# Sums over a head by two rounded products each, in a one-step RWKV-7 and attention decoder layer

## The chip, the cores and the metric

The kernel runs on one core of one Trainium2 chip. The metric is the device time of one execution in microseconds (us); smaller is better. A core has TensorE (PE in the profile, its weight loads PEld), VectorE (DVE), ScalarE (ACT), GpSimd (POOL) and SyncE (SP), each with its own list of instructions in a fixed order. They wait for each other by semaphores.

## What is computed

One layer for a prompt of 512 tokens and 8 sample tokens, 520 columns in all. The input is normalised and multiplied by one weight matrix; its output columns go to 16 RWKV-7 heads and 16 attention heads of 64 each; both results are gated, put together, multiplied by an output matrix and added to the input. The parts of the reference that matter here are the four sums over a head:

```python
kk = heads(k * k_k)
kk = kk / jnp.maximum(jnp.sqrt(jnp.sum(kk * kk, axis=-1, keepdims=True)), L2_EPS)
...
mean = jnp.mean(y, axis=-1, keepdims=True)
var = jnp.mean(jnp.square(y - mean), axis=-1, keepdims=True)
y = ((y - mean) * lax.rsqrt(var + GN_EPS)).reshape(B, T, D_RWKV) * gn_w + gn_b
y = y + (jnp.sum(rh * kh * r_k, axis=-1, keepdims=True) * vh).reshape(B, T, D_RWKV)
...
qn = rms_norm(q, q_norm) * (HEAD_DIM ** -0.5)
kn = rms_norm(ka, k_norm)
```

## The kernel before

Channels lie on the 128 partitions (two heads of 64, a "pair"), tokens in the columns. A prologue normalises and transposes the input. Then come eight RWKV pairs (`pair_a`), eight attention pairs (`pair_b`) and the output product. Every engine's part is written out as its own block of straight code: `block.tensor`, `block.scalar`, `block.vector`, `block.gpsimd`, `block.sync`.

The tile multiplications run through all of it. An fp32 product is made of three products of operands rounded to fp32r: `WH`·`XH`, `WH`·`XL` and `WL`·`XH`, where H is the rounded value and L the rest. A "unit" (`multiply_unit`, L483) is these three for one block of 128 rows, each as two halves of 260 columns, so six matmuls. The four output tiles of the next pair are 64 units. ScalarE rounds a half of the weights (`round_half`, L456), GpSimd subtracts to get its rest (`rest_half`, L466, four instructions), ScalarE copies a finished tile out of PSUM (`evacuate`, L491).

A pair's own work is a chain of short steps, and units of the next pair stand between them on TensorE. How many follow which step is a table, `BEHIND_A` for the RWKV pairs and `BEHIND_B` for the attention pairs. The other engines put their share of those units (rounding, rests, evacuation) behind the step of the same name. `Steps` numbers the steps, `a_pe`, `a_act`, `a_dve`, `a_pool` (and `b_...`) count them.

The beginning of an RWKV pair, as far as the change touches it:

- TensorE: LoRA products (L838), the key sum "kk" (L844, a block matrix `blk` of ones times the squares `KSQ`, plain fp32), three transpositions "tail" (L848), the bonus sum "bonus" (L854, `blk` times `T1` = r·k·r_k), six transpositions "vec" (L862), then the Gram matrices (L871).
- ScalarE: the squares `KSQ` (L1247), three sigmoids (L1250, L1251, L1254), a table load, the tail's copy (L1261), a weight half's rounding (L456), the exponentials `E1`, `E2` (L1265, L1266), the inverse norm (L1268, L1270), two small ones (L1271, L1272).
- VectorE: scans (L1633), `T1`, `KP` and the products (L1637, L1639, L1642), the log decays around each chunk's middle (L1646 to L1652), the key sum's copy from PSUM (L1656), then `AR`, `KTL`, `KK`, `AR` and `KKA` (L1660, L1663, L1665, L1668, L1669). The step "vec" waits for `KKA`; `E1` waits for L1652.
- GpSimd: a weight half's rest, the gate `GG` (L725), the next half's rest.

In an attention pair ScalarE squares `ZB` of the next pair (`squares`, L1372) behind the step "pwt", and TensorE adds the squares up at the beginning of the next pair (L1046, step "ssum", `blkmean` = ones / 64). The first attention pair's squares are made at the end of the last RWKV pair, ahead of `YSQ` (L1341). The group norm's mean and deviations (L1014, L1019) use `blkmean` too.

Of the kernel before, what the change touches and what calls it, by code (L numbers as in the profile page):

```python
# [61 lines left out]
def constants():  # L62
# [6 lines left out]
    out["blkmean"] = (p // HD == f // HD) / HD  # L69
# [96 lines left out]
BEHIND_A = {"lora": 4, "kk": 3, "tail": 5, "bonus": 4, "vec": 4, "g11": 1, "g21": 1, "tokb": 2, "nn23": 4, "dx2b": 2, "dx4b": 2,  # L166
# [38 lines left out]
def build(nc, x_prompt, x_sample, state_wkv, state_shift, cache_k, cache_v, norm_w, w_in, mu_shift,  # L205
# [19 lines left out]
    with ExitStack() as ctx:  # L225
# [16 lines left out]
        ARENA_N = 24660  # L242
# [4 lines left out]
        ident, blk, blkmean = ca["ident"], ca["blk"], ca["blkmean"]  # L247
# [21 lines left out]
        a_mix, b_sq = sem("a_token_shift"), sem("b_squares")  # L269
        o_ltail, o_tail, o_state, o_mix = sem("lora_tail_out"), sem("tail_out"), sem("state_out"), sem("mix_out")  # L270
# [40 lines left out]
        TAIL = aa.take(3, 128)  # L311
        VEC = aa.take(6, 128)
# [4 lines left out]
        SGW, SSM, RN = aa.take(TT), aa.take(TT), aa.take(TT)  # L317
        LS, LC = aa.take(T), aa.take(NC, C + 1)
        E1, E2 = aa.take(NC, C + 1), aa.take(NC, C + 1)
        KP, KK, KKA, T1 = aa.take(TT), aa.take(TT), aa.take(TT), aa.take(TT)  # L320
        KSQ = KKA
# [24 lines left out]
        SQ, LN, RNB = ba.take(2, TT), ba.take(2, TT), ba.take(2, TT)  # L346
        MIXB = ba.take(TT)
        ba.pos = max(ba.pos, mixo_end)
        KTOK = ba.take(QB, 128)
        SKV = ba.take(2, 128)  # L350
        QN = ba.take(TT)
        KN, GGB = ba.take(TT), ba.take(TT)
# [6 lines left out]
        SS_, SP_, SPN = ba.take(NS), ba.take(NS), ba.take(NS)  # L359
# [22 lines left out]
        PE_A = Steps(["lora", "kk", "tail", "bonus", "vec", *GRAMS, "tokb", "tokk", "tokv", "nn23",  # L382
# [5 lines left out]
        ACT_A = Steps(["ksq", "sgw", "sga", "sgg", "tail", "e1", "e2", "ln", "rn", "g", "dcs", "vec",  # L388
# [30 lines left out]
        span_a, span_b = spread(BEHIND_A, PE_A.names), spread(BEHIND_B, PE_B.names)  # L419
# [282 lines left out]
        def _(pool):  # L702
# [16 lines left out]
            def pair_a(i, g, ahead=True):  # L719
                def feed(name):  # L720
                    pool_feed(pool, span_a, g, name, ahead)

                feed("lora")
                pool.wait_ge(a_act, ACT_A.at(i, "sgg"))
                pool.tensor_tensor(GG, GG, Z[:, 3, 1:TT + 1], ALU.mult).then_inc(a_pool, POOL_A.one("gate"))  # L725
                for name in ("kk", "tail", "bonus", "vec", *GRAMS):
                    feed(name)
                pool.wait_ge(a_dve, DVE_A.at(i, "bt"))
# [47 lines left out]
        def _(pe):  # L776
# [47 lines left out]
            def pair_a(i, g):  # L824
# [26 lines left out]
                pe.wait_ge(a_dve, DVE_A.at(i, "prod"))  # L851
                pe.wait_ge(a_act, ACT_A.at(i, "tail"))
                for hf in range(2):
                    mm = pe.matmul(HB[:, 2 + hf, 0:HT], blk, T1[:, hf * HT:(hf + 1) * HT], start=True, stop=True)  # L854
                mm.then_inc(a_pe, PE_A.one("bonus"))
                fill("bonus")

# [6 lines left out]
                fill("vec")  # L864

# [167 lines left out]
            def pair_b(i, g, span, last_one=False):  # L1033
# [8 lines left out]
                pe.wait_ge(b_sq, i + 1)  # L1042
                pe.wait_ge(b_dve, DVE_B.start(i))
                for j in range(2):
                    for hf in range(2):
                        mm = pe.matmul(HB[:, 2 * j + hf, 0:HT], blkmean, SQ[:, j, hf * HT:(hf + 1) * HT],  # L1046
                                       start=True, stop=True)
# [124 lines left out]
        def _(act):  # L1172
# [65 lines left out]
            act.wait_ge(o_ltail, 32)  # L1238

            def pair_a(i, g, z_next, then_b=False):  # L1240
# [6 lines left out]
                act.activation(KSQ, M3[:, 1], ACT.Square, scale=P_["k_k"]).then_inc(a_act, ACT_A.one("ksq"))  # L1247
# [6 lines left out]
                act.activation(GG, Z[:, 3, 1:TT + 1], ACT.Sigmoid).then_inc(a_act, ACT_A.one("sgg"))  # L1254
                if not isinstance(i, int) or i > 0:
# [16 lines left out]
                act.activation(DCS, SGW[:, T:TT], ACT.Exp, scale=-DEC).then_inc(a_act, ACT_A.one("dcs"))  # L1272
                act.wait_ge(a_act, ACT_A.at(i, "tail"))
# [3 lines left out]
                feed("bonus")  # L1277
# [85 lines left out]
            def squares(i):  # L1363
# [17 lines left out]
            def pair_b(i, g, span, fills=True):  # L1381
# [574 lines left out]
```

## Time and profile before

| | |
|---|---|
| median of 3 runs | 1474.96 us (1473.85 to 1478.24) |
| span of the profiled execution, first to last instruction | 1471.8 us |
| time of that execution beside its span | not given by the page |
| granted TensorE clock, mean | 0.997 |
| busy: TensorE, VectorE, ScalarE, GpSimd | 1432.0, 691.5, 514.4, 579.4 us |
| of TensorE's span busy | 97% |
| RWKV pairs | about 100 to 815 us, one every 88.5 us |
| attention pairs | about 815 to 1281 us |

The page gives busy times of each engine and the chain of work that ended last, followed back from the end. The timeline lists instructions of an engine in order of time; neighbours of one line are merged (xcount). A matmul's duration contains its way through the array, so successive matmuls overlap, and what a matmul takes from the next is read from the distance of two starts. One fp32 matmul leaves two records, a rounded one leaves one.

### The profile page before, as it was taken

How to read it: one execution, taken by the hardware profiler on the slowest of the kernel's cores; microseconds unless marked ns; L12 is line 12 of the kernel's file. 1: busy time of each engine (PE TensorE's matmuls, PEld its weight loads, DVE VectorE, ACT ScalarE, POOL GpSimd, SP SyncE). 2: the span in 40 equal slices, each digit the busy share in tenths (PEclk: the TensorE clock that was granted, in tenths of full speed). 3: DMA queues.
4: the chain of work that ended last, by engine and by line, in shares of the span. 5: the costliest groups of instructions: out<-in, count | busy, mean ns of one | idle time of the engine just before them, and what ended most of it. 6: DMA issues, size and time to landing. Idle time of an engine off the chain costs nothing.

```text
span 1471.8 us, 34271 instructions
## 1 busy us (share of the span) xinstructions
PE 1432.0 (97%) x14670; PEld 1344.3 (91%) x14670; DVE 691.5 (47%) x1447; ACT 514.4 (35%) x856; POOL 579.4 (39%) x740
## 2 busy tenths in 40 slices
PE   4999999999999999999999999999999999899998
PEld 4998999999999899999999999989999899699998
DVE  7117475664847557475664435343353444500000
ACT  6233242422514233242422544434444343322221
POOL 6353241422424134241422434434344443954442
PEclk9999999999999999999999999999999999999999
DMA  5333131311313113131311853735537375345361
GB/s 198 84 91 89 35 94 37 82 53 45 89 38 84 44 45 104 26 98 38 83 52 38 204 134 90 166 94 144 129 95 166 93 170 127 131 130 158 102 165 45
DMA packets 252084, 143.08 MB, mean 97 GB/s; under 512 B 12109, under 2 KB 245006, under 8 KB 251406
## 3 DMA queue, kind: packets, MB, share of 16 engines
q1 hardware_dynamic: 228316, 125.90, 33.6%
q10 hardware_dynamic: 23618, 15.00, 3.5%
q8 instruction: 116, 1.90, 0.5%
q14 instruction: 34, 0.28, 0.1%
HBM read 125.36 MB, written 15.45 MB: 96 GB/s over the span
## 4 chain that ended last, share of the span: by engine, by line
PE 85%; DVE 4%; POOL 3%; ACT 1%; issue 1%; ACTq 0%; DVEq 0%; POOLq 0%
PE acc L483 57%; PE head_banks L929 3%; PE head_banks L934 3%; PE head_banks L919 2%; PE head_banks L871 2%; PE head_banks L1077 1%; PE head_banks L1097 1%; POOL XL L764 1%; PE head_banks L997 1%; PE head_banks L1090 1%; PE head_banks L1046 1%; PE head_banks L986 1%; PE head_banks L838 1%; PE head_banks L967 1%; PE head_banks L886 1%
## 5 line engine op out<-in xcount | busy, mean ns | idle before, releaser
L466 POOL TENSOR_TENSOR WL<-WR,WH 128x256 fp32r<-128x256 f32 (+1 forms) x656 | 507.1, 804 | 858.9 <-ACT WH L456 838.5
L483 PE MATMUL acc<-XH,WH 128*128 128x260 f32 (+1 forms) x2624 | 569.4, 298 | 9.5 <-POOL WL L466 6.9
L483 PE MATMUL acc<-XH,WL 128*128 128x260 f32 (+1 forms) x2624 | 528.5, 283 | 0.0
L483 PE MATMUL acc<-XL,WH 128*128 128x260 f32 (+1 forms) x2624 | 527.7, 283 | 0.0
L483 PEld LDWEIGHTS acc<-XH,WH 128*128 128x128 f32 (+1 forms) x2624 | 404.6, 188 | 39.9 <-issue 28.7
L483 PEld LDWEIGHTS acc<-XL,WH 128*128 128x128 f32 (+1 forms) x2624 | 404.3, 188 | 0.0
L483 PEld LDWEIGHTS acc<-XH,WL 128*128 128x128 f32 (+1 forms) x2624 | 403.7, 188 | 0.0
L456 ACT ACTIVATE WH<-WR 128x1024 fp32r<-128x1024 f32 (+1 forms) x164 | 171.5, 1048 | 121.9 <-PE acc L483 114.6
L491 ACT ACTIVATE AREN<-acc 128x520 f32<-128x520 f32 (+1 forms) x82 | 49.4, 603 | 362.1 <-PE acc L483 354.8
L1929 DVE TENSOR_TENSOR AREN<-head_banks,AREN 128x512 f32<-128x512 f32 x16 | 11.1, 692 | 169.1 <-PE head_banks L1148 169.1
L1723 DVE TENSOR_TENSOR AREN<-AREN,head_banks 128x128 f32<-128x128 f32 x160 | 46.3, 289 | 33.3 <-PE head_banks L929 19.0
L1460 ACT ACTIVATE AREN<-head_banks 128x128 f32<-128x128 f32 (+3 forms) x64 | 28.1, 438 | 96.6 <-PE head_banks L1090 96.2
L1717 DVE TENSOR_TENSOR AREN<-head_banks,CA 128x256 f32<-128x256 f32 x80 | 34.0, 425 | 50.8 <-PE head_banks L919 49.8
L929 PE MATMUL head_banks<-AREN 64*64 64x32 f32 x1280 | 52.8, 219 | 3.7 <-DVE AREN L1717 3.7
L1680 DVE TENSOR_TENSOR AREN<-head_banks,CA 128x512 f32<-128x512 f32 x64 | 40.5, 685 | 30.9 <-PE head_banks L871 30.9
L934 PE MATMUL head_banks<-AREN 64*64 64x32 f32 x1280 | 53.3, 219 | 0.0
L1857 DVE CUSTOM_DVE_ANT_0 AREN<-head_banks,AREN 128x128 f32<-128x128 f32 (+3 forms) x64 | 30.7, 487 | 47.7 <-PE head_banks L1077 47.7
L929 PEld LDWEIGHTS head_banks<-AREN 64*64 64x64 f32 x1280 | 46.2, 135 | 7.2 <-issue 6.3
L1870 DVE CUSTOM_DVE_ANT_0 AREN<-AREN 128x128 f32<-128x128 f32 (+3 forms) x64 | 41.3, 645 | 19.8 <-ACT AREN L1449 19.4
L919 PE MATMUL head_banks<-AREN 64*64 64x64 f32 x1280 | 49.2, 221 | 0.0
L919 PEld LDWEIGHTS head_banks<-AREN 64*64 64x64 f32 x1280 | 42.7, 134 | 4.8
L934 PEld LDWEIGHTS head_banks<-AREN 64*64 64x64 f32 x1280 | 46.5, 135 | 0.1
(238 smaller groups left out, 1597.5 us busy)
## 6 DMA issues: line engine op xcount, KB each, us to landing
WR<-in_w_in SPq DMA_DIRECT2D x128, 512.0 KB, 4.1
WR<-in_w_out SPq DMA_DIRECT2D x32, 512.0 KB, 6.9
out<-AREN ACTq DMA_DIRECT2D x32, 256.0 KB, 3.2
AREN<-in_cache_k_win SPq DMA_DIRECT2D x16, 384.0 KB, 8.0
AREN<-in_cache_v_win SPq DMA_DIRECT2D x16, 384.0 KB, 8.9
mix_scratch<-AREN ACTq DMA_DIRECT2D x16, 260.0 KB, 4.2
AREN<-in_x_prompt SPq DMA_DIRECT2D x4, 1024.0 KB, 7.6
AREN<-in_cache_k_win SPq DMA_DIRECT2D x8, 512.0 KB, 6.9
```

The lines of the kernel that those rows point to most:

```text
L456: act.activation(WH[:, place, :, 0:M], WR[:, k % 4, :, 0:M], ACT.Copy).then_inc(s_hi, 1)
L466: rest = pool.tensor_tensor(WL[:, place, j:j + 2, 0:M], WR[:, k % 4, j:j + 2, 0:M], WH[:, place, j:j + 2, 0:M].bitcast(F32), ALU.subtract)
L483: mm = pe.matmul(acc[0:M, hf, 0:HT], w[:, (4 * g + k) % 3, j, 0:M], x[:, kt, hf * HT:(hf + 1) * HT], start=(kt == 0 and n == 0), stop=(kt ...
L491: act.activation(dst, ACC[t % 2][0:M, :, 0:HT], ACT.Copy).then_inc(s_evac, 1)
L919: mm = pe.matmul(HB[k, bank, (q % 4) * 64:(q % 4 + 1) * 64], NN[k, q, k], XT[k, q, :], start=True, stop=True)
L929: mm = pe.matmul(HB[k, bank_y, (q % 4) * 32:(q % 4 + 1) * 32], X[k, q, :], half_of(QT[k, q, :], l, 1), start=True, stop=True)
L934: mm = pe.matmul(HB[k, bank_x, (q % 4) * 32:(q % 4 + 1) * 32], QT[k, q, :], half_of(X[k, q, :], l, 0), start=True, stop=True)
L1680: dve.tensor_tensor(GR[:, c, 4 * h:4 * h + 4, :].rearrange("p (s k) t -> p s k t", s=2), HB[:, bank, :].rearrange("p (s k t) -> p s k t", ...
L1717: dve.tensor_tensor(QT[:, four(h), :], HB[:, bank, 0:256].rearrange("p (q t) -> p q t", q=4), bc(ca[f"lev{l}t"], 4), ALU.mult).then_inc(a_ ...
L1723: dve.tensor_tensor(part, part, HB[:, bank, 0:128].rearrange("p (q n m) -> p q n m", q=4, m=2 ** l), ALU.subtract).then_inc(a_dve, DVE_A.o ...
L1857: dve.tensor_tensor_reduce(out=SC2[:, j % 2, 0:n], in0=HB[:, j % 2, 0:n], in1=BTB[:, h, T - n:T], scale=-1.0, scalar=3e38, op0=ALU.add, op ...
L1870: dve.tensor_tensor_reduce(out=PP[:, j % 2, 0:n], in0=EE[:, j % 2, 0:n], in1=cb["mult"][:, T - n:T], scale=1.0, scalar=0.0, op0=ALU.mult, ...
```

## The change

The key sum, the bonus sum and the attention squares are no longer plain fp32 products. Their right-hand side is rounded to fp32r (`GH`), the rest is subtracted (`GLO`), and two rounded products with the block matrix, itself kept as fp32r (`BLKR`, `MEANR`), are added up in PSUM. ScalarE makes `GH`, GpSimd makes `GLO`. Mean and deviations keep fp32 products, with `MEANR` read as fp32. To find room, buffers are laid over each other, which adds waits on transfers (`o_tail`). The bonus sum is moved behind "vec", a step "kka" that only holds units is put ahead of "vec", and the table `BEHIND_A` is written anew; the units between the LoRA products and the Gram matrices remain 20.

```diff
-BEHIND_A = {"lora": 4, "kk": 3, "tail": 5, "bonus": 4, "vec": 4, "g11": 1, "g21": 1, "tokb": 2, "nn23": 4, "dx2b": 2, "dx4b": 2,
+BEHIND_A = {"lora": 7, "tail": 8, "kka": 2, "vec": 1, "bonus": 2, "g11": 1, "g21": 1, "tokb": 2, "nn23": 4, "dx2b": 2, "dx4b": 2,
...
+        def group_sums(pe, weights, slot, bank):
+
+            for hf in range(2):
+                for n, x in enumerate((GH, GLO)):
+                    mm = pe.matmul(HB[:, bank + hf, 0:HT], weights[:, :], x[:, slot, hf * HT:(hf + 1) * HT],
+                                   start=(n == 0), stop=(n == 1))
+            return mm
...
                 feed("lora")
+                pool.wait_ge(a_ksq, i + 1)
+                pool.tensor_tensor(GLO[:, 0, :], KSQ, GH[:, 0, :].bitcast(F32), ALU.subtract).then_inc(a_krest, 1)
                 pool.wait_ge(a_act, ACT_A.at(i, "sgg"))
                 pool.tensor_tensor(GG, GG, Z[:, 3, 1:TT + 1], ALU.mult).then_inc(a_pool, POOL_A.one("gate"))
-                for name in ("kk", "tail", "bonus", "vec", *GRAMS):
+                for name in ("kk", "tail", "kka"):
                     feed(name)
+                pool.wait_ge(a_act, ACT_A.at(i, "ph"))
+                pool.tensor_tensor(GLO[:, 1, :], T1, GH[:, 1, :].bitcast(F32), ALU.subtract).then_inc(a_prest, 1)
+                for name in ("vec", "bonus", *GRAMS):
+                    feed(name)
...
+            def square_rests(i):
+                for j in range(2):
+                    pool.wait_ge(b_sq, 2 * i + j + 1)
+                    rest = pool.tensor_tensor(GLO[:, j, :], SQ[:, j, :], GH[:, j, :].bitcast(F32), ALU.subtract)
+                rest.then_inc(b_srest, 1)
...
             pair_a(PAIRS - 1, group_b(0))
+            square_rests(0)
...
+                    if name == "pwt" and i < PAIRS - 1:
+                        square_rests(i + 1)
...
-                for hf in range(2):
-                    mm = pe.matmul(HB[:, hf, 0:HT], blk, KSQ[:, hf * HT:(hf + 1) * HT], start=True, stop=True)
-                mm.then_inc(a_pe, PE_A.one("kk"))
+                pe.wait_ge(a_krest, i + 1)
+                group_sums(pe, BLKR, 0, 0).then_inc(a_pe, PE_A.one("kk"))
...
+                pe.wait_ge(a_act, ACT_A.at(i, "tail"))
+                pe.wait_ge(a_prest, i + 1)
+                group_sums(pe, BLKR, 1, 2).then_inc(a_pe, PE_A.one("bonus"))
+                fill("bonus")
...
-                pe.wait_ge(b_sq, i + 1)
+                pe.wait_ge(b_srest, i + 1)
...
+                    mm = group_sums(pe, MEANR, j, 2 * j)
...
                 act.activation(GG, Z[:, 3, 1:TT + 1], ACT.Sigmoid).then_inc(a_act, ACT_A.one("sgg"))
+                act.activation(GH[:, 0, :], M3[:, 1], ACT.Square, scale=P_["k_k"]).then_inc(a_ksq, 1)
...
                 act.activation(DCS, SGW[:, T:TT], ACT.Exp, scale=-DEC).then_inc(a_act, ACT_A.one("dcs"))
+                act.activation(GH[:, 1, :], T1, ACT.Copy).then_inc(a_act, ACT_A.one("ph"))
...
                 if then_b:
                     squares(0)
+                    high_squares()
...
+            def high_squares():
+
+                for j in range(2):
+                    act.activation(GH[:, j, :], ZB[:, j, :], ACT.Square).then_inc(b_sq, 1)
```

**GpSimd, beginning of an RWKV pair.** `WL` is a weight half's rest, L725 and L748 are the gate. Before:

```order
L466 TENSOR_TENSOR WL<-WR,WH 128x256 x3
L725 TENSOR_TENSOR AREN<-AREN 128x520 [waits a_act]
L466 TENSOR_TENSOR WL<-WR,WH 128x256 [waits half_multiplied,half_rounded,w_landed3]
L466 TENSOR_TENSOR WL<-WR,WH 128x256 x3
L466 TENSOR_TENSOR WL<-WR,WH 128x256 [waits half_multiplied,half_rounded,w_landed0]
```

Now:

```order
L479 TENSOR_TENSOR WL<-WR,WH 128x256 x3
L746 TENSOR_TENSOR GLO<-AREN,GH 128x520 [waits a_key_squares]
L748 TENSOR_TENSOR AREN<-AREN 128x520 [waits a_act]
L479 TENSOR_TENSOR WL<-WR,WH 128x256 [waits half_multiplied,half_rounded,w_landed3]
L479 TENSOR_TENSOR WL<-WR,WH 128x256 x3
L752 TENSOR_TENSOR GLO<-AREN,GH 128x520 [waits a_act]
L479 TENSOR_TENSOR WL<-WR,WH 128x256 [waits half_multiplied,half_rounded,w_landed0]
```

The rest of the key squares (L746) stands ahead of the gate, that of the bonus products (L752) between the rests of two weight halves.

**TensorE, the same pair, around "vec" (L862, now L892).** Before:

```order
L854 MATMUL head_banks<-AREN,CA 128x260
...
L483 MATMUL acc<-XH,WL 128x260 x2
L862 MATMUL head_banks<-CA,AREN 8x128 [waits a_act,a_dve]
L862 MATMUL head_banks<-CA,AREN 8x128 x5
L483 MATMUL acc<-XH,WH 128x260 [waits tile_evacuated,half_rest]
```

Now:

```order
L496 MATMUL acc<-XH,WL 128x260 x2
L892 MATMUL head_banks<-CA,AREN 8x128 [waits a_act,a_dve]
L892 MATMUL head_banks<-CA,AREN 8x128 x5
L496 MATMUL acc<-XH,WH 128x260 x2
L496 MATMUL acc<-XL,WH 128x260 x2
L496 MATMUL acc<-XH,WL 128x260 x2
L513 MATMUL head_banks<-GH,BLKR 128x260 [waits a_product_rests,a_act]
L513 MATMUL head_banks<-GLO,BLKR 128x260
```

The bonus sum stood four units ahead of "vec"; it now stands one unit behind it, and waits for GpSimd.

**GpSimd, from the last RWKV pair to the first attention pair.** L746 before and L783 now are the attention bias. Before:

```order
L466 TENSOR_TENSOR WL<-WR,WH 128x256 [waits half_multiplied,half_rounded,w_landed1]
L466 TENSOR_TENSOR WL<-WR,WH 128x256 x3
L466 TENSOR_TENSOR WL<-WR,WH 128x256 [waits half_multiplied,half_rounded,w_landed2]
L466 TENSOR_TENSOR WL<-WR,WH 128x256 x3
L746 TENSOR_SCALAR AREN<-AREN 128x512 [waits b_dve,const_b_landed]
```

Now:

```order
L479 TENSOR_TENSOR WL<-WR,WH 128x256 x3
L764 TENSOR_TENSOR GLO<-AREN,GH 128x520 [waits b_squares] x2
L479 TENSOR_TENSOR WL<-WR,WH 128x256 [waits half_multiplied,half_rounded,w_landed2]
L479 TENSOR_TENSOR WL<-WR,WH 128x256 x3
L783 TENSOR_SCALAR AREN<-AREN 128x512 [waits b_dve,const_b_landed]
```

The rests of the first attention squares (L764) come behind the last weight half of the RWKV stage, and the first sum waits for them.

## Rows read from the trace of the kernel before

**Rows 1.** Page, chain that ended last, shares of the span: by engine, by line
```profile
PE 85%; DVE 4%; POOL 3%; ACT 1%; issue 1%; ACTq 0%; DVEq 0%; POOLq 0%
PE acc L483 57%; PE head_banks L929 3%; PE head_banks L934 3%; PE head_banks L919 2%; PE head_banks L871 2%; PE head_banks L1077 1%; PE head_banks L1097 1%; POOL XL L764 1%; PE head_banks L997 1%; PE head_banks L1090 1%; PE head_banks L1046 1%; PE head_banks L986 1%; PE head_banks L838 1%; PE head_banks L967 1%; PE head_banks L886 1%
```

**Rows 2.** Timeline, TensorE, third RWKV pair: start us, us, line, op, out<-in, xcount
```profile
288.80 0.41 PE L483 MATMUL acc<-XH,WL 128*128 128x260 f32 x2
289.05 1.04 PE L844 MATMUL head_banks<-AREN,CA 128*128 128x260 f32 x4
289.73 0.59 PE L483 MATMUL acc<-XH,WH 128*128 128x260 f32 x2
290.16 0.40 PE L483 MATMUL acc<-XL,WH 128*128 128x260 f32 x2
```

**Rows 3.** Timeline, TensorE, same pair, into and behind the vec step
```profile
299.54 0.40 PE L483 MATMUL acc<-XH,WL 128*128 128x260 f32 x2
299.99 0.82 PE L862 MATMUL head_banks<-CA,AREN 128*8 128x128 f32 x6
...
303.59 2.00 PE L871 MATMUL head_banks<-AREN 64*128 64x256 f32 x16
```

**Rows 4.** Timeline, VectorE, same pair, from k's factor to KKA
```profile
290.34 1.27 DVE L1637 TENSOR_SCALAR AREN<-AREN 128x520 f32<-128x520 f32 x1
291.64 0.70 DVE L1639 SCALAR_TENSOR_TENSOR AREN<-AREN 128x520 f32<-128x520 f32 x1
...
293.92 0.15 DVE L1652 TENSOR_TENSOR AREN<-AREN 128x3 f32<-128x3 f32 x1
...
295.01 0.87 DVE L1660 TENSOR_TENSOR AREN<-AREN 128x512 f32<-128x512 f32 x1 [0.32 <-ACT AREN L1265]
295.80 1.22 DVE L1663 TENSOR_TENSOR AREN<-AREN 128x512 f32<-128x512 f32 x1
296.94 1.23 DVE L1665 SCALAR_TENSOR_TENSOR AREN<-AREN 128x520 f32<-128x520 f32 x1
298.21 1.11 DVE L1668 TENSOR_TENSOR AREN<-AREN 128x512 f32<-128x512 f32 x1
299.24 0.69 DVE L1669 TENSOR_TENSOR AREN<-AREN 128x520 f32<-128x520 f32 x1
```

**Rows 5.** Timeline, GpSimd, same pair; brackets: idle before, what ended it
```profile
290.09 1.22 POOL L725 TENSOR_TENSOR AREN<-AREN 128x520 f32<-128x520 f32 x1
294.58 4.19 POOL L466 TENSOR_TENSOR WL<-WR,WH 128x256 fp32r<-128x256 f32 x4 [3.27 <-ACT WH L456]
```

**Rows 6.** By source line, L1665 and L764: ns min/median/max, first and last start
```profile
L1665 DVE SCALAR_TENSOR_TENSOR AREN<-AREN x8: 747/1229/1234, 120.6 to 739.5; 128x520 f32<-128x520 f32 x8
...
L764 POOL TENSOR_TENSOR XL<-XL,XH x16: 1278/1298/1357, 1251.8 to 1291.8; 128x520 fp32r<-128x520 f32 x16
```

**Rows 7.** Timeline, TensorE, second attention pair, sum of squares
```profile
876.92 1.92 PE L1046 MATMUL head_banks<-AREN,CA 128*128 128x260 f32 x8
878.49 0.60 PE L483 MATMUL acc<-XH,WH 128*128 128x260 f32 x2
878.92 0.40 PE L483 MATMUL acc<-XL,WH 128*128 128x260 f32 x2
```

**Rows 8.** Timeline, ScalarE, third RWKV pair
```profile
287.81 0.65 ACT L1254 ACTIVATE AREN<-AREN 128x520 f32<-128x520 f32 x1
...
295.40 0.63 ACT L1268 ACTIVATE AREN<-AREN 128x520 f32<-128x520 f32 x1
...
296.79 0.19 ACT L1272 ACTIVATE AREN<-AREN 128x8 f32<-128x8 f32 x1
```

**Rows 9.** Timeline, ScalarE, GpSimd, TensorE, end of RWKV stage
```profile
809.78 0.64 ACT L1341 ACTIVATE AREN<-AREN 128x520 f32<-128x520 f32 x1 [0.36 <-DVE AREN L1784]
...
811.50 3.31 POOL L466 TENSOR_TENSOR WL<-WR,WH 128x256 fp32r<-128x256 f32 x4 [8.53 <-ACT WH L456]
...
815.45 1.92 PE L1046 MATMUL head_banks<-AREN,CA 128*128 128x260 f32 x8
```

More of the change, by code:

```diff
@@ L241, in build @@
         BIAS = sb("BIAS", [128, 3])
-        ARENA_N = 24660
+        GH = sb("GH", [128, 2, TT], F32R)
+        GLO = sb("GLO", [128, 2, TT], F32R)
+        BLKR = sb("BLKR", [128, 128], F32R)
+        MEANR = sb("MEANR", [128, 128], F32R)
+        ARENA_N = 22488
         AREN = sb("AREN", [128, ARENA_N])
@@ L310, in build @@
         ST = aa.take(128)
-        TAIL = aa.take(3, 128)
-        VEC = aa.take(6, 128)
+        TAIL = U[:, 0:3, :]
         RV = aa.take(6, HD)
@@ L316, in build @@
         early = aa.pos
-        SGW, SSM, RN = aa.take(TT), aa.take(TT), aa.take(TT)
-        LS, LC = aa.take(T), aa.take(NC, C + 1)
+        SSM = aa.take(TT)
+        RN = SSM
+        LS = AREN[:, aa.pos:aa.pos + T]
         E1, E2 = aa.take(NC, C + 1), aa.take(NC, C + 1)
         KP, KK, KKA, T1 = aa.take(TT), aa.take(TT), aa.take(TT), aa.take(TT)
+        VEC = AREN[:, aa.pos:aa.pos + 768].rearrange("p (a b) -> p a b", a=6)
+        LC, SGW = aa.take(NC, C + 1), aa.take(TT)
         KSQ = KKA
@@ L345, in build @@
         ba.pos = m3_at
-        SQ, LN, RNB = ba.take(2, TT), ba.take(2, TT), ba.take(2, TT)
-        MIXB = ba.take(TT)
-        ba.pos = max(ba.pos, mixo_end)
+        SP_ = AREN[:, ba.pos:ba.pos + NS]
+        SQ = ba.take(2, TT)
+        LN = RNB = SQ
         KTOK = ba.take(QB, 128)
         SKV = ba.take(2, 128)
-        QN = ba.take(TT)
-        KN, GGB = ba.take(TT), ba.take(TT)
+        QN, KN = ba.take(TT), ba.take(TT)
+        assert ba.pos <= mixo_end - TT
+        ba.pos = mixo_end - TT
+        MIXB = ba.take(TT)
+        GGB = ba.take(TT)
         VTOK = ba.take(QB, 128)
@@ L358, in build @@
         BTS = ba.take(NS)
-        SS_, SP_, SPN = ba.take(NS), ba.take(NS), ba.take(NS)
+        SS_ = ba.take(NS)
+        SPN = SP_
         SE = SS_
@@ L381, in build @@
         last = LEVELS - 1
-        PE_A = Steps(["lora", "kk", "tail", "bonus", "vec", *GRAMS, "tokb", "tokk", "tokv", "nn23",
+        PE_A = Steps(["lora", "kk", "tail", "vec", "bonus", *GRAMS, "tokb", "tokk", "tokv", "nn23",
                       *[x for l in LV if l < last
@@ L387, in build @@
                       f"y{NC - 1}", "st", "mean", "var"])
-        ACT_A = Steps(["ksq", "sgw", "sga", "sgg", "tail", "e1", "e2", "ln", "rn", "g", "dcs", "vec",
+        ACT_A = Steps(["sgw", "sga", "sgg", "tail", "e1", "e2", "ln", "rn", "g", "dcs", "ph", "vec",
                        "nn01", "tokb", "tokk", "tokv", "nn23",
@@ L850, in pair_a @@
                 fill("tail")
[L851 to L856, printed above, removed]
+                fill("kka")
                 pe.wait_ge(a_dve, DVE_A.at(i, "kka"))
@@ L1246, in pair_a @@
                 act.wait_ge(a_mix, DVE_M.at(i, "mix"))
-                act.activation(KSQ, M3[:, 1], ACT.Square, scale=P_["k_k"]).then_inc(a_act, ACT_A.one("ksq"))
+                act.activation(KSQ, M3[:, 1], ACT.Square, scale=P_["k_k"])
                 feed("lora")
@@ L1276, in pair_a @@
                 act.dma_start(tails(shift_s), TAIL[1:NB + 1, :, :]).then_inc(o_tail, 16)
-                feed("bonus")
+                feed("kka")
                 act.wait_ge(a_pe, PE_A.at(i, "vec"))
@@ L1284, in pair_a @@
                     act.dma_start(vec_d[i][:, h], VEC[0:NB, :, HD * h:HD * (h + 1)]).then_inc(o_vec, 16)
+                feed("bonus")
                 for name in GRAMS:
@@ L1316, in pair_a @@
                     feed(s)
+                act.wait_ge(o_tail, done(1, i, 32))
                 for c in range(NC):
@@ L1369, in squares @@
                     act.wait_ge(a_dve, DVE_A.at(PAIRS - 1, "bon"))
-                    act.wait_ge(a_pe, PE_A.at(PAIRS - 1, "vec"))
+                    act.wait_ge(a_pe, PE_A.at(PAIRS - 1, "bonus"))
                 for j in range(2):
-                    sq = act.activation(SQ[:, j, :], ZB[:, j, :], ACT.Square)
-                sq.then_inc(b_sq, 1)
+                    act.activation(SQ[:, j, :], ZB[:, j, :], ACT.Square)
+            def high_squares():
+                for j in range(2):
+                    act.activation(GH[:, j, :], ZB[:, j, :], ACT.Square).then_inc(b_sq, 1)
             pair_a(0, group_a(1), next_a(0))
```

17 lines of the change are left out of this document (11 added, 6 removed).

## Prediction

> **What bounds the kernel now.** I read the page's chain first, then the timeline of one RWKV pair engine by engine. In the chain TensorE holds 85% and the tile multiplications alone 57% [rows 1]: the kernel ends when TensorE has got through its list, and time leaves only if TensorE has less to do, or waits less. So two things are to be seen: what the replaced sums cost there, and where TensorE is waited into.
>
> A key sum (two fp32 products of 260 columns) starts at 289.05, the next tile unit at 289.73, and that unit's second pair of products at 290.16 [rows 2]. Between rounded products a pair takes 288.80 to 289.05, so 0.25, or 0.12 each. The 0.43 after the key sum is 0.18 too long: the fp32 products are still running out. Two fp32 products thus cost 0.68 + 0.18 = 0.86 us.
>
> The place to wait is the transposition of the per-token vectors (step "vec", L862). TensorE's last pair before it starts at 299.54, so it is free at about 299.79; L862 starts at 299.99 [rows 3], just after VectorE's product KKA (L1669) ends at 299.24 + 0.69 = 299.93 [rows 4]. VectorE is already last here, by 0.2 us. TensorE coming earlier to this step gains nothing, and every delay of VectorE's chain lands on TensorE whole.
>
> **What VectorE's chain is sensitive to.** GpSimd's gate (L725) runs 290.09 to 291.31 [rows 5]; VectorE's L1637 starts at 290.34 and ends at 291.61, 0.3 after the gate. GpSimd's four rests of a weight half (L466) run 294.58 to 298.77, and in that time L1663, L1665 and L1668 take 1.22, 1.23 and 1.11; outside, L1639 and L1669 take 0.70 and 0.69 [rows 4]. The eight L1665 of the trace take 0.75 at the least and 1.23 in the median [rows 6]. So an operation on two SBUF tensors on one of the two engines stands until the other's is through, and they take turns. The Trainium skill (SBUF — State Buffer, "Who interferes with whom") states this as a lock held for the whole instruction, the second to issue being fully blocked; the rows agree, with a little overlap at the ends.
>
> **The change, part by part**, in the times of this same pair.
>
> *Products.* Two fp32 products become four rounded ones: 4 x 0.12 = 0.48 for 0.86, a gain of 0.38 per sum. In an attention pair four fp32 products take 876.92 to 878.49, and the next pair of products is late by the same 0.18 [rows 7]: 1.75, against 8 x 0.12 = 0.96, a gain of 0.79. Eight such pairs: -6.3 us. Their new squares and rests have cover there: the squares are issued after the step "pwt", and 3 + 2 + 8 tile units of six products, 0.72 each, lie between that step and the next sum, 9.4 us; so I cost them at nothing, except in the first pair (below). If that cover went, each would cost up to two rests of 1.3 us.
>
> *RWKV pair, first collision.* The rest of the key squares takes the gate's place on GpSimd at 290.09; its input is ready, since the new ScalarE squares follow L1254 (ends 288.46) by about 0.7 [rows 8]. GpSimd's subtractions of 520 columns to a rounded tensor (L764) take 1.28 at the least [rows 6]; so 290.27 (the scan before it lets go) to 291.55. L1637 then ends at 291.84. Only now comes the gate, to about 292.74, and L1639, which ran free in 0.70, stands behind it and ends at 293.30 instead of 292.34: +0.96. If the rest took only the gate's 1.22 it would be some 0.9; if the two blocked each other end to end, 1.22.
>
> *The weight rests.* Their stream starts at 294.58 as before: ScalarE's L456 waits for the first unit after the tail, and TensorE comes there at the same time (seven units instead of four and three, a shorter sum, and about 0.4 of waiting at the key sum for its rest at 291.55). Before, the four slots held up L1660, L1663, L1665 and L1668 by 0.2 + 0.5 + 0.5 + 0.4 = 1.6. Now VectorE is 0.96 late, and the small operations up to L1652 (was done at 294.07) fall into the first two slots, so that L1652 ends at about 296.1; E1 on ScalarE waits for it, 296.15 to 296.77; L1660 and L1663 follow behind the last slot, 298.0 and 298.6; ScalarE's L1268 and L1270 come 1.8 later and L1665 ends at about 299.4 instead of 298.17: +1.2.
>
> *Second collision.* The rounding of the bonus products is the last of ScalarE's series behind L1272: L1272 ended at 296.98 [rows 8], now about 298.7, plus 0.6 for the rounding, so GpSimd gets the rest of the products at 299.4. That is when L1668 starts. L1668 to 300.1, the rest to 301.24, then L1669 to 301.79, against 299.93: +1.86. L862 starts at about 301.85; TensorE, which starts the ten units between the tail and L862 at about 292.4, would be there at 299.6, and waits 2.2 us where it waited 0.2.
>
> *Behind L862.* Before, 299.99 to 303.59 with four units [rows 3]. Now three of them and the bonus sum of 0.48 in the place of one unit of 0.72: -0.24. The rest of the products (301.24) is there before TensorE asks for it (303.2).
>
> *A pair in sum:* +1.86 - 0.24 = +1.6; eight pairs +12.9 us. Unknown is how the turns fall. Low end: only one of the two collisions is paid, +0.9 - 0.24 = +0.66, eight times +5.3. High end: both at full length, 1.22 + 1.28 - 0.24 = +2.26, +18. By the Trainium skill's lock taken to the letter it would be this high end. I take the value from the turns, because rows 4 show them.
>
> *First attention pair.* Two more ScalarE squares (0.6 each step) stand ahead of YSQ (L1341, 809.78) and so ahead of the rounding of the next weight half; GpSimd's L466 moves from 811.50 to about 812.1, takes turns with the output operations of VectorE until about 815.4, and only then come two rests of 1.28 and one VectorE turn: 818.8. TensorE is at the sum at 815.45 [rows 9], and nothing else is left for it: +3.4. Between 0 (the rests go first) and 4.5.
>
> *Rest.* Two copies of 128 columns at the start, 0.3 us at the most; the buffers laid over each other add waits on transfers that ended tens of microseconds before: nothing. The tail's group is moved behind the key sum and does the same work.
>
> **Sum.** +12.9 - 6.3 + 3.4 = +10.0 on the span of 1471.8: 1481.8. The page gives the span alone; the median of the runs, 1474.96, lies 3.2 above it. So 1484.9 us, slower by 0.7%. A measurement of this kernel can tell about 0.3%, 4.4 us, from no change.
>
> **Rivals.**
> - *VectorE's chain keeps its length* (chance 0.24): the two rests slip into gaps. For it: GpSimd is idle 291.31 to 294.58 and after 298.77 [rows 5]. Against: the gate is queued right behind the first rest, and ScalarE's series ends just when L1668 and L1669 run. Then eight times -0.24, and -6.3, with up to +3.4: -8.2 to -4.8, 1466.8 to 1470.2, faster. It decides at L1669: up to 299.6 TensorE does not wait at all, and each 0.1 later costs 0.8 us in all. Had L1669 come even 0.5 earlier, the whole of 16 x 0.38 + 6.3 = 12.4 us would be gained, 1462.6; nothing in the diff makes VectorE earlier.
> - *One collision is paid* (0.20): the second rest comes after L1669, because ScalarE is later still, or L1639 slips in ahead of the gate. +5.3 - 6.3 + 3.4 = +2.4: 1477.4, no change that can be told.
> - *Four rounded products take as long as the two fp32 ones* (0.02): the change does not do what it says. Then the attention pairs gain nothing, the part behind L862 is 0.14 longer instead of 0.24 shorter, and 8 x 2.0 + 3.4 = +19.4 gives 1494.4. Against it: the tile units beside them are the same products of the same size, at 0.12 [rows 2].
>
> **How the numbers follow.** Forecast 0.54, with a range of its own from 8 x 0.9 (a pair's term between one collision and two) - 6.3 + 0 = +0.9 to +18 - 6.3 + 4.5 = +16.2, that is 1475.9 to 1491.2; 0.02 of it lies within 4.4 us. The first rival lies below 1470.5 whole, the second inside 4.4 us, the third above. So faster 0.24, same 0.20 + 0.02 = 0.22, slower 0.52 + 0.02 = 0.54. The range for 8 in 10 takes in most of the first rival and the forecast up to its upper end: 1466.5 to 1491.5.
>
> **What would show it.** Right: in each RWKV pair VectorE's `KP` (L1639 before, L1686 now) at about 1.4 us instead of 0.70, KKA's end some 1.9 later relative to the LoRA products, and idle TensorE time of about 2 us before the vec transposition, over 16 us in the list of waits, released by VectorE; once some 3 us before the first attention sum, released by GpSimd; four products of 0.12 per sum. Wrong: if the vec step waits under 0.5 us per pair, or if `KP` stays at 0.70, the collisions are not there and the time falls by the products' gain.

## The result and the profile after

The changed kernel takes 1482.13 us (median of 8 runs, 1479.78 to 1484.9), the kernel before beside it 1475.15 us (8 runs, 1473.45 to 1478.6). The ratio is 1.0043, with a 95% interval of 1.0032 to 1.0054: slower by about 0.4%, where 0.7% was forecast. The profiled execution has a span of 1479.9 us (forecast 1481.8; before 1471.8) and takes 1482.02 us.

TensorE is busy 1425.8 us instead of 1432.0, so it has less to do, and is later all the same. The list of waits on TensorE (engine, tensor, line, what released it: us in all, times, longest) says where:

```profile
PE head_banks L892 <- DVE AREN L1715: 10.6, 7, 1.6
...
PE head_banks L513 <- POOL GLO L764: 2.9, 1, 2.9
PE head_banks L513 <- POOL GLO L746: 2.8, 1, 2.8
```

L892 is the vec step, L1715 `KKA`: the wait that was forecast. The first attention sum's wait (L764) was forecast too, the one for a rest of key squares (L746) was not: 0.4 in each pair was counted there, not 2.8 in the first.

**Products.** In the third RWKV pair the changed TensorE's timeline reads so (columns as in [rows 2]; LoRA products, key sum, tail, vec step, bonus sum):

```profile
287.31 1.92 PE L875 MATMUL head_banks<-AREN 96*128 96x260 f32 x8
...
294.39 0.36 PE L513 MATMUL head_banks<-GH,BLKR 128*128 128x260 f32 x1
294.59 0.28 PE L513 MATMUL head_banks<-GLO,BLKR 128*128 128x260 f32 x1
...
302.22 0.40 PE L496 MATMUL acc<-XH,WL 128*128 128x260 f32 x2
304.13 0.82 PE L892 MATMUL head_banks<-CA,AREN 128*8 128x128 f32 x6 [1.51 <-DVE AREN L1715]
...
305.50 0.28 PE L513 MATMUL head_banks<-GH,BLKR 128*128 128x260 f32 x1
...
305.98 0.40 PE L496 MATMUL acc<-XH,WH 128*128 128x260 f32 x2
```

The bonus sum takes 305.50 to 305.98, so 0.48: four products of 0.12. Answering to [rows 7], eight products of an attention sum take 890.15 to 891.12, 0.97:

```profile
890.15 0.28 PE L513 MATMUL head_banks<-GH,MEANR 128*128 128x260 f32 x1
...
891.12 0.40 PE L496 MATMUL acc<-XH,WH 128*128 128x260 f32 x2
```

From one attention sum to the next it is 60.71 us instead of 61.50 (third pair on): 0.79 less, the figure of the forecast.

**VectorE's chain.** To lay this pair over the one before, take 2.92 off every time after: the LoRA products start at 287.31, and before at 284.39, by the same timeline of the kernel before:

```profile
284.39 1.92 PE L838 MATMUL head_banks<-AREN 96*128 96x260 f32 x8
```

VectorE after, from k's factor to `KKA`; it answers to [rows 4]:

```profile
293.26 1.27 DVE L1683 TENSOR_SCALAR AREN<-AREN 128x520 f32<-128x520 f32 x1
294.57 1.49 DVE L1685 SCALAR_TENSOR_TENSOR AREN<-AREN 128x520 f32<-128x520 f32 x1
...
297.63 0.55 DVE L1698 TENSOR_TENSOR AREN<-AREN 128x3 f32<-128x3 f32 x1
298.11 0.69 DVE L1702 TENSOR_SCALAR AREN<-head_banks 128x520 f32<-128x520 f32 x1
298.89 1.23 DVE L1706 TENSOR_TENSOR AREN<-AREN 128x512 f32<-128x512 f32 x1
300.04 1.23 DVE L1709 TENSOR_TENSOR AREN<-AREN 128x512 f32<-128x512 f32 x1
301.20 0.75 DVE L1711 SCALAR_TENSOR_TENSOR AREN<-AREN 128x520 f32<-128x520 f32 x1
301.98 1.48 DVE L1714 TENSOR_TENSOR AREN<-AREN 128x512 f32<-128x512 f32 x1
303.38 0.69 DVE L1715 TENSOR_TENSOR AREN<-AREN 128x520 f32<-128x520 f32 x1
```

GpSimd in the same stretch: rest of the key squares, gate, weight half's rests, rest of the products. It answers to [rows 5]:

```profile
293.02 1.22 POOL L746 TENSOR_TENSOR GLO<-AREN,GH 128x520 fp32r<-128x520 f32 x1
294.21 1.29 POOL L748 TENSOR_TENSOR AREN<-AREN 128x520 f32<-128x520 f32 x1
297.43 3.29 POOL L479 TENSOR_TENSOR WL<-WR,WH 128x256 fp32r<-128x256 f32 x4 [1.94 <-ACT WH L469]
301.48 1.43 POOL L752 TENSOR_TENSOR GLO<-AREN,GH 128x520 fp32r<-128x520 f32 x1 [0.76 <-ACT GH L1310]
```

Read the two together. `KP` (L1685) starts 0.36 after the gate and takes 1.49 instead of 0.70: it stands until the gate (to 295.50) is through. L1698, three columns, is held 0.4 by the first weight rest. L1702 reads PSUM and runs free beside the second. L1706 and L1709 are held by the third and fourth. The rest of the products starts at 301.48, ahead of L1714, and holds that one (1.48 instead of 1.11); L1715 is free again. The delay against before, 2.92 taken off: 0.80 at `KP`'s end, 1.19 at L1698's, 0.86 at L1711's, 1.22 at `KKA`'s.

From the first LoRA product to the vec step ("LoRA to vec" below) it is thus 16.82 us instead of 15.59 (+1.23), from vec to the Gram matrices 3.39 instead of 3.61 (-0.22): +1.0 per pair.

**First attention sum.** GpSimd, then TensorE, answering to [rows 9]:

```profile
821.25 3.29 POOL L479 TENSOR_TENSOR WL<-WR,WH 128x256 fp32r<-128x256 f32 x4 [9.08 <-ACT WH L469]
...
824.50 3.08 POOL L764 TENSOR_TENSOR GLO<-AREN,GH 128x520 fp32r<-128x520 f32 x2
```

```profile
824.58 0.40 PE L496 MATMUL acc<-XH,WL 128*128 128x260 f32 x2
827.85 0.36 PE L513 MATMUL head_banks<-GH,MEANR 128*128 128x260 f32 x1 [2.87 <-POOL GLO L764]
```

**What nobody had counted: the clock behind a long wait.** Stretches of the changed kernel (us, each engine's busy time with its count, granted clock, DMA share, GB/s): the two waits, and what follows each. Granted 0.50 is the 1.2 GHz level, 1.00 the 2.4 GHz level.

```profile
111.90:114.70 2.80, 0.04 (x1) 0.03 (x1) 2.80 (x4) 1.78 (x2) 2.80 (x4) 1.00 0.58 163
116.00:119.00 3.00, 3.00 (x16) 3.00 (x16) 2.83 (x8) 2.19 (x4) 0.92 (x2) 0.50 0.22 65
...
825.10:827.80 2.70, 0.00 (x0) 0.00 (x0) 1.70 (x4) 0.52 (x1) 2.49 (x2) 1.00 1.13 255
829.40:832.40 3.00, 3.00 (x16) 3.00 (x15) 0.63 (x1) 2.97 (x5) 0.00 (x0) 0.50 1.15 272
```

In the kernel before, the same place of the first pair is at the 2.4 GHz level, with 26 matmul records in 3 us instead of 16:

```profile
116.00:119.00 3.00, 3.00 (x26) 2.91 (x24) 2.87 (x7) 2.08 (x4) 2.17 (x4) 1.00 0.22 65
```

Each such stretch is 3.41 us long. The first attention pair takes 62.30 instead of the 60.71 of its neighbours, so there it costs 1.6 us.

The span grows from 1471.76 to 1479.94, by sections: start -0.3, first RWKV pair +1.9, second +1.3, the next five +5.3, from the eighth to the first attention sum +4.2, first attention pair +0.8 (-0.8 for the products, +1.6 for the clock), the other six -4.7, the end -0.3.

### The profile page after: what moved, and what is told of

It is laid out like the page before. It is cut to its first block and busy times, and to the rows that moved or that the text cites. A ratio compares the mean times of both kernels' runs of the same rounds, so it can differ in the third digit from the quotient of the medians.

```text
span 1479.9 us, 34362 instructions
## 1 busy us (share of the span) xinstructions
PE 1425.8 (96%) x14670; PEld 1340.3 (91%) x14670; DVE 706.2 (48%) x1447; ACT 532.9 (36%) x890; POOL 614.0 (41%) x772
```

## Experiments

The theory: GpSimd's two new rests collide with VectorE's chain at two places, and what the chain loses is what TensorE waits at vec. A first rival: the two collisions act by themselves and add up. A second: the new ScalarE work (a square, a rounding) makes the chain late, not GpSimd. The first four kernels were timed beside 20 runs of the kernel before (median 1475.99).

### The gate behind the rest of the products

```diff
-                pool.wait_ge(a_act, ACT_A.at(i, "sgg"))
-                pool.tensor_tensor(GG, GG, Z[:, 3, 1:TT + 1], ALU.mult).then_inc(a_pool, POOL_A.one("gate"))
                 for name in ("kk", "tail", "kka"):
                     feed(name)
                 pool.wait_ge(a_act, ACT_A.at(i, "ph"))
                 pool.tensor_tensor(GLO[:, 1, :], ...
+                pool.wait_ge(a_act, ACT_A.at(i, "sgg"))
+                pool.tensor_tensor(GG, GG, Z[:, 3, 1:TT + 1], ALU.mult).then_inc(a_pool, POOL_A.one("gate"))
```

> The changed kernel with GpSimd's gate moved from behind the rest of the key squares to behind the rest of the bonus products; nothing else. From the first LoRA product to the vec transposition the changed kernel takes 16.82 us, the kernel before 15.59. Theory (VectorE and GpSimd take turns on SBUF, the last one decides): KP runs free again in 0.70 instead of 1.49, but the four weight rests then fall on L1706, L1709, L1711 and L1714 and the rest of the products on KKA, so KKA comes only 0.2 earlier: 16.6, and 1480.5 us (0.2 x 8 less than 1482.1). Rival 1 (each collision costs its own length and they add up): 0.79 earlier, 16.0, and 1475.8 us. Rival 2 (the delay comes from ScalarE's two new roundings or from the table of units, not from GpSimd): 16.8, 1482.1 us, KP's time without effect.

Measured: 1480.99 us (1477.98 to 1483.28), ratio 1.0029 (1.0012 to 1.0045); LoRA to vec 16.46. VectorE in the third pair:

```profile
294.12 0.70 DVE L1685 SCALAR_TENSOR_TENSOR AREN<-AREN 128x520 f32<-128x520 f32 x1
...
301.65 1.60 DVE L1715 TENSOR_TENSOR AREN<-AREN 128x520 f32<-128x520 f32 x1
```

`KP` is back at 0.70, as it must be if the gate held it. But only 0.36 of the 0.79 arrives at vec: the chain, earlier again, meets all four weight rests, as before the change, and the rest of the products now holds `KKA`, 1.60 instead of 0.69.

### The rest of the products behind KKA

```diff
                 pool.wait_ge(a_act, ACT_A.at(i, "ph"))
+                pool.wait_ge(a_dve, DVE_A.at(i, "kka"))
                 pool.tensor_tensor(GLO[:, 1, :], ...
```

> The changed kernel with one wait more: GpSimd takes the rest of the bonus products only when KKA is done. Theory: L1714 runs in 0.69 instead of 1.48, KKA comes 0.8 earlier, 16.0 us from LoRA to vec; the rest is then ready only about 0.45 after TensorE asks for it one unit behind vec, so a pair gains 0.35, 2.7 us in all: 1479.4. Rival 1 (adding up): the same here, 16.0. Rival 2 (ScalarE or the table): 16.8, and the bonus sum's wait on top, 1485 or more.

Measured: 1480.42 us (1478.66 to 1483.0), ratio 1.0032 (1.0022 to 1.0042); LoRA to vec 16.05, vec to the Gram matrices 3.87. TensorE in the third pair:

```profile
302.81 0.82 PE L893 MATMUL head_banks<-CA,AREN 128*8 128x128 f32 x6 [0.71 <-DVE AREN L1716]
...
304.60 0.36 PE L513 MATMUL head_banks<-GH,BLKR 128*128 128x260 f32 x1 [0.25 <-ACT AREN L1318]
```

The vec step waits 0.71 instead of 1.51. The bonus sum, one unit behind, now comes before its rest: 0.48 of the 0.77 gained are lost again there. The row names ScalarE's copy of the vectors (L1318), but on ScalarE the sum waits only for an earlier step, the tail's copy; the rest on GpSimd runs from 303.19 to 304.45, and in the next kernel the same 0.25 is put down to it.

### Both moves

The two edits together.

> Both moves together. Theory: no GpSimd subtraction but the weight rests meets VectorE's chain to KKA: 15.6 us from LoRA to vec, as before the change, so 1.05 less for both than the 0.2 + 0.8 alone; TensorE waits about 0.45 at the bonus sum, so a pair gains 0.8, 6.4 us in all: 1475.7. Rival 1: 15.2 (0.79 + 0.8 off). Rival 2: 16.8, no gain.

Measured: 1476.34 us (1473.92 to 1485.2), ratio 1.0005 (0.9988 to 1.0021); LoRA to vec 15.54, vec to the Gram matrices 3.87. With neither collision the chain has the length of the kernel before (15.59), although every new square, rounding and rest is still made. The vec step waits 0.21:

```profile
285.73 1.92 PE L876 MATMUL head_banks<-AREN 96*128 96x260 f32 x8
...
301.27 0.82 PE L893 MATMUL head_banks<-CA,AREN 128*8 128x128 f32 x6 [0.21 <-DVE AREN L1716]
```

So in the steady pairs it is the place of GpSimd's instructions, and not ScalarE's work or the table of units, that made the chain late. The first pair is still longer than before (LoRA to the Gram matrices 22.73 against 21.12). The moves do not add up: 0.36 and 0.77 alone, 1.28 together.

### No rests

The products with `GLO` and GpSimd's subtractions are left out, so the sums lack what rounding took away; the waits go to ScalarE's rounded values instead.

```diff
-                for n, x in enumerate((GH, GLO)):
-                    mm = pe.matmul(HB[:, bank + hf, 0:HT], weights[:, :], x[:, slot, ...
+                mm = pe.matmul(HB[:, bank + hf, 0:HT], weights[:, :], GH[:, slot, ...
...
-                pool.tensor_tensor(GLO[:, 0, :], KSQ, ...
...
-                pool.tensor_tensor(GLO[:, 1, :], T1, ...
...
-            square_rests(0)
```

> GpSimd's new subtractions are taken out, and with them the products with GLO: each sum is the product of the rounded squares or products alone, the rest is left out of the result. ScalarE's roundings, the table of units and the order of the steps stay. Theory: KKA comes as before the change, 15.6 us from LoRA to vec; behind vec three units and 0.24 instead of four units, so 0.5 less per pair than before, 4.0 in all; the attention sums take 0.48 instead of 1.75, 10.2 in all; no wait ahead of the first attention sum: 1475.2 - 14.2 = 1461. Rival 2 (ScalarE's roundings or the table delay KKA): still 16.8, the RWKV pairs 0.7 longer than before, 1471.

Measured: 1465.62 us (1463.45 to 1466.58), ratio 0.9925 (0.9909 to 0.9941); LoRA to vec 15.26. ScalarE's new work is all there, and the chain is shorter than before the change: the rival with ScalarE falls. In its trace one middle pair is 3.5 us longer at the lower clock (below). The first pair too is 4.0 longer than the forecast has it, from LoRA to the Gram matrices: there TensorE waits 3.3 at vec, for VectorE, and 6.83 us at the lower clock follow. The other seven pairs, with chains 0.3 shorter than forecast, give 2 back. Together these roughly account for what 1465.6 lies above the 1461 expected.

### The sums as fp32 products again

From here on beside 13 runs of the kernel before (median 1474.43).

```diff
-                for n, x in enumerate((GH, GLO)):
-                    mm = pe.matmul(HB[:, bank + hf, 0:HT], weights[:, :], x[:, slot, ...
+                mm = pe.matmul(HB[:, bank + hf, 0:HT], weights, slot[:, hf * HT:(hf + 1) * HT], start=True, stop=True)
...
-                group_sums(pe, BLKR, 0, 0).then_inc(a_pe, PE_A.one("kk"))
+                group_sums(pe, blk, KSQ, 0).then_inc(a_pe, PE_A.one("kk"))
```

and the same for the bonus and attention sums; one wait of GpSimd behind the rest of the products is moved from `bt` to `bon`.

> The three sums are plain fp32 products again, as in the kernel before; roundings, rests, waits, buffers and the order of all steps stay as in the changed kernel. This prices the products alone. Theory (two fp32 products 0.86 us, four rounded ones 0.48): a key sum and a bonus sum are 0.38 longer each, but only the bonus sum, which stands behind the vec step, shows in the time, because TensorE waits for VectorE at vec in any case: the pair from vec to the Gram matrices 3.39 + 0.38 = 3.77, LoRA to vec unchanged at 16.8; attention period 60.71 + 0.79 = 61.50; in sum 8 x 0.38 + 8 x 0.79 = +9.4 on the changed kernel, about 1491.5. Rival (rounded products cost what fp32 ones do, and the attention pairs became shorter through the new order): 1482, attention period 60.7.

Measured: 1495.91 us (1492.85 to 1498.16), ratio 1.0144 (1.013 to 1.0158); vec to the Gram matrices 3.78, LoRA to vec 16.91, attention sums 61.49 apart. So 0.39 per bonus sum and 0.78 per attention sum, as expected, and the rounded products do pay. The key sum's share shows, against the expectation, by 0.09: the tail comes later, and with it the weight rests, by 0.4, so that the rest of the products meets `KKA` (1.60) and not the product before it. Against 1482.13 the whole is 4 us more than these terms give; 3.0 of it are one middle pair at the lower clock.

### The first attention rests early, twice

```diff
                 for name in PE_A.names[PE_A.index["tokb"]:]:
+                    if name == "mean" and i == PAIRS - 1:
+                        square_rests(0)
                     feed(name)
...
             pair_a(PAIRS - 1, group_b(0))
-            square_rests(0)
```

> The rests of the first attention squares are put ahead of the rests of GpSimd's last weight halves in the last RWKV pair; all else as in the changed kernel. Theory: TensorE's wait of 2.9 us at the first attention sum goes, and with it the stretch of 3.4 us at the lower clock that follows it and cost 1.6 us there (first attention pair 62.3 instead of 60.7): about -4.5, 1477.6. Rival 1 (the stretch at the lower clock comes anyway, wherever the wait is): -2.9, 1479.2. Rival 2 (the weight half that now comes 2.6 us later on GpSimd is waited for in its place): no gain, 1482.

Measured: 1480.05 us (1478.72 to 1482.9, 5 runs), ratio 1.0041 (1.0028 to 1.0054). The wait and the stretch at the lower clock behind it are gone in the trace, and the way from the eighth pair's Gram matrices to the second attention sum is 4.6 us shorter (130.2 instead of 134.8), but the time shows little of it: a stretch at the lower clock in a middle pair takes 3.0 back. So the same kernel was run again, beside the changed kernel itself and 17 runs of the kernel before (median 1475.18).

> The changed kernel itself once more, beside the next run, so that the two are compared on the same chip. It also tells which stretches at the lower clock belong to the program: if they follow from its waits, they stand at the same places as before (about 24 us, 116 us behind the first key sum's wait, 829 us behind the first attention sum's wait, 1263 us); if they fall by chance, others come and go. Expected 1482, span 1480.

> The first attention rests put early, once more. In its first trace the last RWKV pair and the first attention sum were 4.6 us shorter, as the theory wants, but one pair in the middle (at 521 us) had a stretch of 6.8 us at the lower clock that cost 3.0 us, and the first key sum's stretch was twice as long; the median gained nothing that can be told. Theory: those stretches are not this kernel's but fall in some executions of every version; then the ratio to the changed kernel beside it is 1477.5 / 1482 = 0.997, and the stretch at 521 us is absent or elsewhere. Rival: the earlier rests bring it, and it stands at 521 us again, with no gain: 1.000.

Measured: the changed kernel 1486.29 us (1481.69 to 1487.53), ratio 1.0061 (1.0044 to 1.0078); with early rests 1478.82 us (1477.34 to 1481.92), ratio 1.0025 (1.0015 to 1.0035). Beside each other the early rests gain 7.5 us, but this is not the price of the move: 3.0 of it fall in a middle pair at the lower clock, which only the changed kernel's trace has this time. The section from the eighth Gram matrices to the second attention sum is 4.5 to 4.6 us shorter in both pairs of traces. The changed kernel's stretches near 24, 116 and 1263 us and behind the first attention sum's wait are there again (23.7, 115.9, 1269.6, 832.7); the one at 163.7 is new. GpSimd and TensorE of the second trace:

```profile
819.31 2.17 POOL L766 TENSOR_TENSOR GLO<-AREN,GH 128x520 fp32r<-128x520 f32 x2 [7.02 <-ACT GH L1419]
```

```profile
824.68 0.40 PE L496 MATMUL acc<-XH,WL 128*128 128x260 f32 x2
824.92 0.28 PE L513 MATMUL head_banks<-GH,MEANR 128*128 128x260 f32 x1
```

The rival that blamed the early rests for the stretch at 521 us falls: the same kernel ran through that place at full clock the second time. First and second trace:

```profile
521.50:528.20 6.70, 6.70 (x38) 6.35 (x39) 0.83 (x2) 2.49 (x5) 2.78 (x4) 0.50 0.04 10
```

```profile
521.50:528.20 6.70, 6.70 (x60) 6.63 (x59) 3.16 (x8) 1.21 (x3) 2.80 (x4) 1.00 0.27 76
```

### Three moves and one unit more ahead of the bonus sum

```diff
-BEHIND_A = {"lora": 7, "tail": 8, "kka": 2, "vec": 1, "bonus": 2, ...
+BEHIND_A = {"lora": 7, "tail": 8, "kka": 2, "vec": 2, "bonus": 1, ...
```

with the gate behind the rest of the products, that rest behind `KKA`, and the first attention rests early.

> The gate behind the rest of the products, that rest behind VectorE's last product before vec, the first attention rests early, and two units instead of one between vec and the bonus sum (one behind it), so that the bonus sum does not wait for its late rest. Theory: LoRA to vec 15.5 as with both moves alone, vec to the Gram matrices 3.4 instead of 3.87 (8 x 0.48 = -3.8), -4.5 at the first attention sum: 1476.3 - 3.8 - 4.5 = 1468.0, below the kernel before by about 0.5%. Rival (what is taken from one wait comes back in the next, since VectorE's chain behind vec or the Gram matrices' own inputs come last anyway): vec to the Gram matrices stays at 3.9, 1472.

Measured: 1470.25 us (1468.06 to 1473.56), ratio 0.9974 (0.9964 to 0.9984), span 1466.3: faster than the kernel before, and 0.7% below the changed one. LoRA to vec 15.53, vec to the Gram matrices 3.53 (3.4 expected; the rival said 3.9). Of the waits at vec and at the first sums its list has left:

```profile
PE head_banks L513 <- POOL GLO L746: 2.8, 1, 2.8
PE head_banks L894 <- DVE AREN L1717: 1.5, 7, 0.2
```

0.2 per pair at vec, as before the change, and the first pair's key sum, which none of the moves touches. (The 0.7% compares the two ratios, as each kernel was timed beside its own runs of the kernel before.)

## Why the prediction was right

**Products: right to 0.01.** 0.38 per sum was forecast, 0.39 is the bonus sum's price by the fp32 experiment; 0.79 per attention pair was forecast and measured.

**First collision: right in kind, a little smaller.** +0.80 at `KP`'s end instead of +0.96. The rest began 0.17 earlier than forecast and took 1.22, not the 1.28 of L764; the gate behind it took 0.07 longer than forecast. (The prediction's L1686 is the second line of L1685.)

**The weight rests: the step that was mis-sized.** Said was that L1698 (L1652 before) would fall behind two of the four slots and end 2.0 later, and L1711 1.2 later. Only one slot held it: it ended 1.19 later, L1711 0.86. The copy from PSUM took the second slot for nothing. Three of the four slots held VectorE, in place of four before.

**Second collision: right place, other order.** Forecast was L1668, then the rest, then L1669 behind it, +0.66 more. Measured: the rest came first, held the former by 0.37 more than the weight rest had held it before, and left the latter alone. So a steady pair costs +1.0 us instead of +1.6, eight of them 8.0 instead of 12.9. The signs that were named came smaller by the same: `KKA` 1.22 later and not 1.9, 1.5 of waiting at vec and not 2, 10.6 in the list of waits and not over 16.

**First attention sum: right.** A wait of 2.87 was measured, 3.4 forecast; the sum comes 3.2 later behind the eighth pair's Gram matrices (72.5 against 69.3).

**Missed, in the other direction.** First, the first pair, for which the forecast used the third: LoRA to vec grows by 2.1 there (17.48 to 19.59) and not, as in the steady pairs, by 1.2. Before:

```profile
110.58 2.94 DVE L1633 TENSOR_TENSOR_SCAN AREN<-CA,AREN 128x128 f32<-128x128 f32 x4 [6.11 <-ACT AREN L1250]
...
121.35 0.69 DVE L1668 TENSOR_TENSOR AREN<-AREN 128x512 f32<-128x512 f32 x1
```

After, ScalarE and VectorE; the LoRA products start at 104.95, before at 105.23:

```profile
106.60 0.30 ACT L1272 ACTIVATE BLKR<-CA 128x128 fp32r<-128x128 f32 x1
106.80 0.30 ACT L1273 ACTIVATE MEANR<-CA 128x128 fp32r<-128x128 f32 x1
```

```profile
110.70 2.95 DVE L1679 TENSOR_TENSOR_SCAN AREN<-CA,AREN 128x128 f32<-128x128 f32 x4 [6.52 <-ACT AREN L1286]
...
122.40 1.48 DVE L1714 TENSOR_TENSOR AREN<-AREN 128x512 f32<-128x512 f32 x1
```

The scans start 0.4 later behind the LoRA products, since the two copies of the block matrices, which the forecast put at 0.3 at the most "at the start", stand on ScalarE ahead of this pair's sigmoids. `KP` ends another 0.8 later, as in the third pair, and L1711 0.1. The rest of the products adds the last 0.8, because L1668 ran free here before (0.69) and L1714 does not (1.48).

The key sum's wait of 2.8 was not counted either: GpSimd ends a weight half only at 113.38, the rest of the squares follows to 114.56, and TensorE has been there since 111.9. But it is not what made this pair longer, for TensorE has to wait for VectorE at vec all the same. In the second trace of the early rests it waits as long at the key sum, no stretch at the lower clock follows, and it still waits at vec; LoRA to vec is 19.48 there:

```profile
124.68 0.82 PE L893 MATMUL head_banks<-CA,AREN 128*8 128x128 f32 x6 [1.50 <-DVE AREN L1716]
```

Where VectorE's chain is shorter the key sum's place counts: with both moves `KKA` ends 18.52 behind the LoRA products, and TensorE, with 3.41 us at the lower clock behind the key sum, comes to vec at 19.35.

Second, the clock behind the first attention sum's wait, 1.6 us.

The steady RWKV pairs were put 4.9 us too high. The first pair's 0.9, 0.3 in the second and 0.2 in the next five together, and the clock's 1.6 make 3.0 too low, so the span came out 1.9 below the forecast. The median lies 2.8 below, since 3.2 was added to the span for it and 2.2 would have been right. That the size came so near is partly luck: the sign rested on the collisions, which the moves confirm, the size on errors of both signs.

**Rivals.** "VectorE's chain keeps its length" is what the version with three moves makes true, and it is then faster, as the rival said: LoRA to vec 15.53; 1470.25 is the upper edge of its 1466.8 to 1470.2. The chain's length alone was not enough, though: with both moves LoRA to vec is 15.54 too, but the bonus sum waits, the first attention sum's wait stands, and the time is that of the kernel before. "One collision is paid" is what the first two experiments make true: +0.65 and +0.72 per pair (LoRA to the Gram matrices, 19.85 and 19.92 against 19.20) where the rival had +0.66. Both were over 4 us slower than before and not 2.4, since the first pair costs more (+1.6 and +1.5), and on top come in the trace of the first the clock at the first attention sum, in that of the second 3.0 us at the lower clock in the eighth pair.

The Trainium skill (SBUF — State Buffer, "Who interferes with whom") has the lock between the two engines, held for a whole instruction; the forecast's high end, +2.26, took it that both rests cost the chain their full length. The trace gives +1.0, and that does not speak against the lock: an instruction holds up its neighbour only for the time in which both want to run. `KP` started 0.36 behind the gate and lost 0.79 of the gate's 1.29; the rest of the products cost 0.37 in the third pair, since a weight rest had held the same product before.

## What to carry to other kernels

A cheaper product on the engine that bounds is paid for by whoever prepares its operands: look at whom the preparing instruction locks out, and put it behind the last step of the chain that the bounding engine waits for, not where its input happens to be ready. Such collisions do not add up, so move all suspects together as well as each alone. And look at the first and the last turn of a loop by themselves: the steady pair told nothing of what the first pair paid, nor of the wait at the first attention sum, which also cost clock.

## What was not expected of the hardware

A wait of 2.8 to 2.9 us, with TensorE running densely until then, was mostly followed by a stretch at the 1.2 GHz level, 3.41 us long or twice that. Of six traces with the wait at the first attention sum four have 3.41 us right behind it; the five without the wait have none there. Of nine with the wait at the first key sum seven have a stretch near 115 us (6.83 with fp32 sums and in the first trace of the early rests, 3.41 else); two, the rest behind `KKA` and the second trace of the early rests, have not. The version without rests has no wait there, but one of 3.3 at the first vec, and 6.83 us behind it. So such a wait is often, but not always, followed by a loss of clock; where the wait was removed, at the first attention sum, the stretch was gone too.

Another stretch, 6.83 us long with 3.0 to 3.5 us lost, comes and goes in the middle of RWKV pairs, without a long wait before it. Each time it begins right behind a series of small products (64x64 blocks, 32 or 64 columns). It is found in the second trace of the changed kernel (163.7 us), without rests (425.9), with fp32 sums (524.5), with the rest behind `KKA` (786.0) and in the first trace of the early rests (521.5), in no other. It begins 37 us behind the pair's vec step each time. Two kernels show it in one execution and not in the next. It is of the size by which runs of one kernel differ; why it falls in one pair and not in another was not found out.
